# Reading each turned tile back directly behind its own write, with the last stage's weight batches moved behind two later tiles

### What is the reference?

```python
        x = x + jnp.einsum('bsd,de->bse', merged, w_out[layer])

        pe = jnp.einsum('bsk,kd->bsd', p[layer], w_ple[layer])
        pg = jax.nn.sigmoid(jnp.einsum('bsd,de->bse', rms_norm(x, norm_ple[layer]), w_ple_gate[layer]) + b_ple_gate[layer])
        x = x + pg * pe
    return x
```

### What was edited?

In the loop over the eight tiles at the end of the sync engine's program, the read of a tile now stands directly behind that tile's own write, where it stood behind the write of the next tile. The batches of four weight pieces, of the last stage's 20, that stood behind the writes of tiles 0 and 1 (its pieces 4 to 7 and 8 to 11) now stand behind the writes of tiles 2 and 5, ahead of the read of the same tile. Pieces 0 to 3 are loaded ahead of the loop and pieces 12 to 19 behind it, as before.

```diff
+PG_AT = (2, 5)
...
             load_pieces(loaded, FIRST_PG + RAW)
-            for t in range(NT + 1):
-                if t < NT:
-                    sp.wait_ge(xg_done, t + 1)
-                    if t >= XGT_SLOTS:
-                        sp.wait_ge(xgT_in[t % XGT_SLOTS], 16 * (t // XGT_SLOTS))
-                    for i in range(QUADS):
-                        sp.dma_start(xgt_dram[t % XGT_SLOTS, :, :, i].rearrange("b i j -> i b j"),
-                                     xg[t % 2][i * QUAD:(i + 1) * QUAD].rearrange("p (b j) -> p b j", j=QUAD)
-                                     ).then_inc(xg_out[t % 2], 16)
-                    if t < 2:
-                        load_pieces(FIRST_PG + RAW * (t + 1), FIRST_PG + RAW * (t + 2))
-                if t >= 1:
-                    r = t - 1
-                    sp.wait_ge(xg_out[r % 2], 16 * QUADS * (r // 2 + 1))
-                    sp.dma_start(m_lo[:, :, r * P:(r + 1) * P].bitcast(F32),
-                                 xgt_dram[r % XGT_SLOTS].rearrange("(k b) i a j -> (b i) k (a j)", b=QUADS)
-                                 ).then_inc(xgT_in[r % XGT_SLOTS], 16)
+            for t in range(NT):
+                sp.wait_ge(xg_done, t + 1)
+                if t >= XGT_SLOTS:
+                    sp.wait_ge(xgT_in[t % XGT_SLOTS], 16 * (t // XGT_SLOTS))
+                for i in range(QUADS):
+                    sp.dma_start(xgt_dram[t % XGT_SLOTS, :, :, i].rearrange("b i j -> i b j"),
+                                 xg[t % 2][i * QUAD:(i + 1) * QUAD].rearrange("p (b j) -> p b j", j=QUAD)
+                                 ).then_inc(xg_out[t % 2], 16)
+                if t in PG_AT:
+                    m = PG_AT.index(t) + 1
+                    load_pieces(FIRST_PG + RAW * m, FIRST_PG + RAW * (m + 1))
+                sp.wait_ge(xg_out[t % 2], 16 * QUADS * (t // 2 + 1))
+                sp.dma_start(m_lo[:, :, t * P:(t + 1) * P].bitcast(F32),
+                             xgt_dram[t % XGT_SLOTS].rearrange("(k b) i a j -> (b i) k (a j)", b=QUADS)
+                             ).then_inc(xgT_in[t % XGT_SLOTS], 16)
             load_pieces(FIRST_PG + 3 * RAW, PIECES)
```

### What did one profiled run look like?

The page is one execution under the profiler, slowest core; times in us unless marked ns, Lnnn a source line. Parts: engine busy times, 40 slices in busy tenths (PEclk is TensorE's granted clock), DMA queues, the critical chain, the costliest instruction groups (busy, mean ns, idle before and its releaser), DMA issues.

```text
span 1304.1 us, 17169 instructions
## 1 busy us (share of the span) xinstructions
PE 1289.5 (99%) x5866; PEld 1069.3 (82%) x5866; DVE 767.3 (59%) x1408; ACT 453.5 (35%) x1084; POOL 517.9 (40%) x500
## 2 busy tenths in 40 slices
PE   9999999999999999999999999999999999998998
PEld 6887888888888888888888888888888888886787
DVE  6799887861666666666766550277223466246423
ACT  7455655642323333233332775312100011223100
POOL 7985434404258433142242324350294415122220
PEclk9999999999999999999999999999999999999999
DMA  6232232242367676666765676474299536068311
GB/s 248 80 113 78 76 105 67 79 147 58 88 159 160 160 190 158 158 158 144 170 160 148 171 195 180 137 263 173 89 367 380 160 124 194 1 160 174 110 41 49
DMA packets 346728, 191.43 MB, mean 147 GB/s; under 512 B 221552, under 2 KB 303504, under 8 KB 346640
## 3 DMA queue, kind: packets, MB, share of 16 engines
q1 hardware_dynamic: 306208, 114.50, 34.7%
q10 hardware_dynamic: 40432, 75.82, 16.3%
HBM read 134.79 MB, written 55.46 MB: 146 GB/s over the span
## 4 chain that ended last, share of the span: by engine, by line
PE 89%; DVE 5%; DMA 2%; ACT 1%; SPq 1%; issue 1%; POOL 1%; POOLq 0%; DVEq 0%; ACTq 0%
PE bank L1412 28%; PE bank L1417 28%; PE bank L1416 28%; PE bank L1552 2%; PE bank L1540 2%; DMA m_lo<-xgt_dram 1%; DVE xc L1131 1%; SPq L636 1%; PE bank L1457 0%; DVE xg L1368 0%; DMA gain_mix<-in_gain_mix 0%; POOL ring L682 0%; DVE xg L1371 0%; DVE ibuf L1158 0%; DVE tbuf L1150 0%
## 5 line engine op out<-in xcount | busy, mean ns | idle before, releaser
L686 POOL TENSOR_SCALAR ring<-raw 128x512 fp32r<-128x512 f32 x221 | 163.6, 740 | 702.2 <-PE bank L1417 460.0
L682 POOL TENSOR_TENSOR ring<-raw,ring 128x512 fp32r<-128x512 f32 x221 | 313.7, 1420 | 18.4
L1412 PE MATMUL bank<-hn,ring 128*128 128x512 f32 x640 | 251.9, 394 | 1.6 <-DVE sgbuf L1119 1.2
L1417 PE MATMUL bank<-hn,ring 128*128 128x512 f32 x640 | 249.2, 389 | 0.0
L1416 PE MATMUL bank<-hn,ring 128*128 128x512 f32 x640 | 249.1, 389 | 0.0
L1412 PE MATMUL bank<-ring,hn 128*128 128x512 f32 x576 | 232.8, 404 | 0.0
L1417 PE MATMUL bank<-ring,hn 128*128 128x512 f32 x576 | 225.8, 392 | 0.0
L1416 PE MATMUL bank<-ring,hn 128*128 128x512 f32 x576 | 225.4, 391 | 0.0
L1412 PEld LDWEIGHTS bank<-hn,ring 128*128 128x128 f32 x640 | 120.2, 188 | 26.8 <-DVE sgbuf L1119 1.7
L1417 PEld LDWEIGHTS bank<-hn,ring 128*128 128x128 f32 x640 | 120.1, 188 | 25.1
L1416 PEld LDWEIGHTS bank<-hn,ring 128*128 128x128 f32 x640 | 120.3, 188 | 23.9
(11 more groups left out here) (178 smaller groups left out, 2011.1 us busy)
## 6 DMA issues: line engine op xcount, KB each, us to landing
raw<-in_w_tail_s SPq DMA_DIRECT2D x104, 256.0 KB, 3.6
turn_dram<-qkr SPq DMA_DIRECT2D x192, 64.0 KB, 2.1
qkT<-turn_dram SPq DMA_DIRECT2D x48, 256.0 KB, 2.8
g_in<-gate_dram ACTq DMA_DIRECT2D x48, 256.0 KB, 3.6
raw<-in_w_rnn_s SPq DMA_DIRECT2D x45, 256.0 KB, 2.6
raw<-in_w_qkv_s SPq DMA_DIRECT2D x48, 192.0 KB, 3.1
gate_dram<-g_out ACTq DMA_DIRECT2D x32, 256.0 KB, 2.4
raw<-in_w_qkv_s SPq DMA_DIRECT2D x48, 128.0 KB, 3.0
```

What stands on the lines that cost most here:

```text
L682: nc.gpsimd.tensor_tensor(ring[:, ring_slot(p), 1], raw[:, p % RAW], ring[:, ring_slot(p), 0].bitcast(F32), ALU.subtract).then_inc(w_ready, 1)
L686: nc.gpsimd.tensor_scalar(ring[:, ring_slot(p), 0], raw[:, p % RAW], 1.0, 1.0, ALU.mult, ALU.mult).then_inc(hi_cut, 1)
L1412: ins = T.matmul(out, lhs[0], rhs[0], start=first, stop=False)
L1417: return T.matmul(out, lhs[1], rhs[0], start=False, stop=last)
```

### How long did it take before?

| what | value |
|---|---|
| time, median of 3 runs (range) | 1306.36 us (1306.33 to 1307.39) |
| profiled execution: time, span | 1305.92 us, 1304.1 us |
| TensorE busy | 1289.5 us, 99% |
| VectorE, ScalarE, GpSimd busy | 767.3 us, 453.5 us, 517.9 us |
| GpSimd L686 and L682, mean of one | 740 ns, 1420 ns |
| load of one 256 KB tail piece, issue to landing | 3.6 us (median) |
| chain of waits: TensorE, VectorE, DMA | 89%, 5%, 2% |

### What was expected?

TensorE was taken to bound the kernel and the changed stretch; saving 1.88 + 4.12 + 1.7 = 7.7 us gave 1298.7 us, and 0.8 us of new PLE piece wait made it 1299.5 us, range 1298.0 to 1303.6.

### What happened to the run time?

The edit hardly moved the run time (+0.17%).

| | before | after |
|---|---|---|
| time, median of 20 runs | 1306.82 us | 1308.84 us |
| lowest to highest | 1304.03 to 1308.08 | 1307.77 to 1310.92 |
| ratio (95% interval) | | 1.0017 (1.0010 to 1.0024) |
| profiled execution: time, span | 1305.92, 1304.1 us | 1307.77, 1306.0 us |
| reads of tiles 0 and 6 issued at | 1164.41, 1200.78 us | 1155.69, 1201.56 us |

The kernel became 0.17% slower, about 2 us, clear of its noise. The forecast had been 7 us faster.

What follows compares the result with a forecast made beforehand.

Steps and rivals of the forecast that it cites:

- TensorE's two bank waits: Behind the merge product, TensorE waits 1.88 us and 4.12 us for banks VectorE reads or frees; both should go.
- the matmuls at the lower clock behind them: Nine TensorE matmuls behind the second bank wait, at a pitch of 0.42 us instead of 0.23; 1.7 us to be saved.
- the round of the sync engine's queue: Write issues, landing, then read of one tile: some 5 us a tile, below TensorE's 5.45 us.
- The first term: In a tile's queue round, the last write issue comes about 1.7 us after the first.
- the second: In a tile's queue round, the writes take 2.7 us to land before the read.
- The late batch: Weight batch with the first PLE piece, behind tile 5's write, which was put at 1181 to 1183.
- the wait for the PLE piece: TensorE's new wait at the PLE product: pieces ready at 1187 to 1191, 0 to 2 us, 0.8 us kept.
- The way to a slower kernel: Crowded queues, tile 5's write 6 us later, PLE pieces 8 us late, clock falls: about 1308.5 us; chance of slower 0.08.
- The read of tile 6: In the sync engine's loop, put near 1192, its low part near 1199; TensorE wants the bank at about 1201.6.

### Why was the prediction wrong?

The kernel was forecast to become 7 us faster and became 2 us slower. The main cause: with the read of a tile directly behind its own write on one in-order engine, every tile is a closed round of write, landing and read. In the change this round takes 7.2 us or more (7.0 us or more with the batches at two other places). That is longer than the 6 us of the kernel before, than the 5.45 us that TensorE needs for a tile's 24 matmuls in the product with `w_out`, and than the 6.8 us of a tile's 30 matmuls in the last stage (its PLE products begin at 1187.94 and 1194.74 in the kernel before). Whatever stands last in that chain then holds TensorE. In the change it is the weight batch behind the write of tile 5, which holds the first piece of the PLE (per-layer embedding) product, with a wait of 7.38 us. With the batches behind the writes of tiles 1 and 3 it is the low part of the turned tile 6: VectorE makes it ahead of the operation that frees the bank of the first PLE product, TensorE waits 6.2 us for that bank, and the kernel takes 1308.63 us against 1307.33. With the batches at their old places it is that bank again, 4.8 us, and 1309.63 us against 1307.37. With the reads issued by ScalarE, so that the sync engine waits for no landing, the same batches as in the change give 1304.12 us against 1307.37.

Point by point:

- That TensorE's two bank waits, 1.88 and 4.12 us, and the matmuls at the lower clock behind them, 1.7 us, were all that could be had here, was right as an account: the change has neither wait. What it lost instead, 7.38 + 0.23 + 1.8 us, is 1.7 us more.
- The step that failed is the round of the sync engine's queue, put at "some 5 us a tile": last write issue 1.7 us after the first, 2.7 us to land, then the read. The first term was the issuing of tile 0's write, the second a median of the kernel before, where VectorE waited for the previous read's data and five of the eight writes were issued in 2.2 to 2.3 us. In the change a write goes out 0.4 us behind a read. The kernel before had one such write, 0.48 us behind the read at 1164.41, and it took 5.15 us to issue:

```profile
1164.89 5.15 SPq L636 DMA_DIRECT2D xgt_dram<-xg  x4
```

  The chain of waits of the change shows one such round (start, duration, what):

```profile
1178.94 0.38 SPq L643
...
1179.43 0.52 SPq L636
1179.95 0.04 issue
1179.99 1.40 SPq L636
1181.39 0.04 issue
1181.43 1.53 SPq L636
1182.96 0.04 issue
1183.01 3.10 DMA xgt_dram<-xg
1186.10 0.02 issue
1186.12 0.38 SPq L643
```

  The last write issue comes 3.6 us behind the first, and it lands 3.1 us later: 0.4 + 0.1 + 3.6 + 3.1 = 7.2 us. So of the two terms it was mainly the issuing that was put too low, by 1.9 us, and the landing by 0.4. Before, two tiles took 12 us (reads of tiles 2 and 4 that ended each other's chains issued at 1176.10 and 1188.20), with VectorE's work in the loop, but without a landing of a write in it.
- The late batch follows from that error. Tile 0 was read at 1155.69, 8.7 us earlier than before. But from there to the read of tile 6 passed 45.9 us, 7.6 a tile with both batches, where the forecast allowed some 36 us and the kernel before took 36.4 (1164.41 to 1200.78). Tile 5's write ended its issues at 1190.8 and the batch followed, where 1181 to 1183 had been forecast, and the wait for the PLE piece was 7.4 us, where 0 to 2 had been allowed. The way to a slower kernel had been described nearly as it came (crowded queues, tile 5's write and the PLE pieces late, the clock down again, 1308.5 us), but the chance of it was put at 0.08.
- The read of tile 6, put near 1192, was issued at 1201.56. The wait for the PLE piece hid this second loss, as the run with the batches behind the writes of tiles 1 and 3 shows: there the piece is in time and the bank wait takes its place.

How the DMA engines spend such a round is seen in windows (stretch, its length, then busy time and instructions of TensorE, weight loads, VectorE, ScalarE and GpSimd, granted clock, DMA share, GB/s):

```profile
1178.50:1180.00 1.50, 1.50 (x9) 1.23 (x8) 0.98 (x2) 0.00 (x0) 1.42 (x2) 1.00 0.00 0
1180.00:1181.50 1.50, 1.50 (x8) 1.27 (x7) 1.47 (x2) 0.00 (x0) 0.23 (x1) 1.00 0.47 131
1181.50:1185.00 3.50, 3.50 (x18) 2.88 (x17) 1.59 (x3) 1.87 (x4) 0.00 (x0) 1.00 1.32 239
1185.00:1185.50 0.50, 0.50 (x4) 0.42 (x3) 0.49 (x2) 0.09 (x1) 0.00 (x0) 1.00 0.28 27
1185.50:1187.00 1.50, 1.50 (x8) 1.24 (x7) 0.81 (x2) 0.00 (x0) 0.00 (x0) 1.00 0.00 0
```

Nothing moves from 1178.5 to 1180.0 and from 1185.5 to 1187.0, around these two issues of a read; in between the read and the next write crowd together at 239 GB/s. So this round has a stretch of about 1.5 us in which the engines are empty, and one in which a write and a read share them. The page "DMA: Bandwidth & Descriptors" of the Trainium skill, section "Anatomy of one DMA — SWDGE (gpsimd) path", gives a DMA issued by GpSimd a nearly constant cost of about 2 us besides its data. The DMAs here are issued by the sync engine. The empty 1.5 us around these reads are near that in size; that they have the same cause no run here shows.

That the second queue helped is, by these rows, the sync engine's freedom and not faster DMA. With the reads on ScalarE's queue the writes still took 4.0 us to land (4.4 in the change) and those of tile 5 still 4.0 us to issue (4.2), while the weight batch behind tile 5's write left the sync engine at 1185.41 where it had left at 1190.80. The page "DMA: Bandwidth & Descriptors" of the Trainium skill, section "Issuing engines are not separate DMA queues", says that DMAs started by different engines run on the same 16 DMA engines and interleave; the 4.0 us agree. It adds that starting them from several engines saves only the time to initiate them, usually small. Here what went was the sync engine's waiting for landings, 16.8 us over the eight tiles, and the ratio went from 1.0017 to 0.9974.

The batches' new places did no harm by themselves: with them and the old read order the kernel took 1305.56 us against 1307.37 (ratio 0.9990, 0.9981 to 0.9999). Its gain is small as the bank wait of 4.0 us remained. What stays open is why a write close behind a read is issued and lands more slowly (the shared DMA engines, or its small pieces meeting the read's); no run separated these. Nor did a run take away the sync engine's wait and leave the reads on its queue.

### What carries over to other kernels?

A read put directly behind its own write on an in-order queue shortened the first tile's way here (read 8.7 us earlier) and lengthened the period of all (from 6 to 7.2 us or more). Before such a change, count the closed loop (read issue, write issues, landing), with durations taken from writes that go out behind a read, and compare it with the pace of the engine that is to be fed. An issue or landing time measured where the queue was quiet did not hold once the change made the queue busy. And where two chains are late at once, removing the wait that shows may only uncover the other: look up when the second one would have been needed.

### What was unexpected of the hardware?

With a 512 KB read issued 0.4 us ahead, the four 128 KB writes of a tile took 3.9 to 5.3 us to issue in the change, and those of tile 0, with no read ahead, 2.26 us: the issuing engine itself is held. And TensorE's granted clock fell also without one long wait: with the reads on ScalarE's queue, two waits of 1.42 and 1.89 us, which ended 2.8 us apart, were followed by matmuls at a pitch of 0.43 us from 1194.53 to 1197.52 (granted clock 0.50 from 1195.0 to 1197.8, the lower level, 1.2 GHz). A single wait of 1.88 us in the kernel before was followed by the pitch of 0.23 (granted clock 1.00 from 1198 to 1200, the upper level, 2.4 GHz).
